# Starting bytes of the matmul operands in on-chip memory: weight sections, normalised tokens and inner feed-forward tiles apart instead of together

**Profile.** The page is one execution under the profiler, slowest core; times in us unless marked ns, Lnnn a source line. Parts: engine busy times, 40 slices in busy tenths (PEclk is TensorE's granted clock), DMA queues, the critical chain, the costliest instruction groups (busy, mean ns, idle before and its releaser), DMA issues.

```text
span 1715.0 us, 24468 instructions
## 1 busy us (share of the span) xinstructions
PE 1700.4 (99%) x9153; PEld 1427.0 (83%) x9153; DVE 1041.4 (61%) x1716; ACT 759.6 (44%) x1332; POOL 806.3 (47%) x617
## 2 busy tenths in 40 slices
PE   9999999999999999999999999999999999999999
PEld 7777788888888888888888888888888888887987
DVE  5877567555565963654575555678387844237752
ACT  4443644222223355653622222235544557667650
POOL 6635336555555463323365555652623235443342
PEclk9999999999999999999999999999999999999999
DMA  9735237444444243222364444442322223334522
GB/s 368 253 135 207 92 108 271 171 172 171 171 171 160 98 150 109 75 99 74 126 256 166 165 169 171 171 172 74 99 74 68 73 78 99 105 99 123 155 87 74
DMA packets 114828, 242.64 MB, mean 141 GB/s; under 512 B 6144, under 2 KB 27776, under 8 KB 114736
## 3 DMA queue, kind: packets, MB, share of 16 engines
q1 hardware_dynamic: 112560, 237.20, 40.1%
q10 hardware_dynamic: 2176, 4.19, 0.8%
HBM read 239.21 MB, written 2.16 MB: 141 GB/s over the span
## 4 chain that ended last, share of the span: by engine, by line
PE 91%; DMA 3%; DVE 2%; ACT 1%; POOL 1%; issue 1%; SPq 1%; POOLq 0%; DVEq 0%; ACTq 0%
PE bank L242 42%; PE bank L656 20%; PE bank L1657 5%; PE bank L1623 4%; PE bank L453 3%; PE bank L432 2%; PE bank L1625 2%; DMA ct<-cumd 2%; PE bank L1741 1%; PE bank L1729 1%; DMA ring_s<-in_ada_rows 1%; PE bank L2230 1%; PE bank L1705 1%; PE bank L416 1%; DVE fP L1834 1%
## 5 line engine op out<-in xcount | busy, mean ns | idle before, releaser
L2732 POOL TENSOR_TENSOR wsp<-raw,wsp 128x512 fp32r<-128x512 f32 x516 | 761.2, 1507 | 810.4 <-ACT wsp L197 810.4
L242 PE MATMUL bank<-xT,wsp 128*128 128x512 f32 x2016 | 464.9, 390 | 0.0
L242 PEld LDWEIGHTS bank<-xT,wsp 128*128 128x128 f32 x2016 | 377.8, 188 | 79.8 <-issue 0.9
L197 ACT ACTIVATE wsp<-raw 128x1024 fp32r<-128x1024 f32 x131 | 138.8, 1060 | 465.1 <-PE bank L656 240.3
L656 PE MATMUL bank<-wsp,hT 128*128 128x512 f32 x1344 | 308.2, 389 | 0.0
L242 PE MATMUL bank<-wsp,xT 128*128 128x512 f32 x1248 | 297.9, 394 | 0.6 <-DVE xT L523 0.3
L656 PEld LDWEIGHTS bank<-wsp,hT 128*128 128x128 f32 x1344 | 252.3, 188 | 52.3
L242 PEld LDWEIGHTS bank<-wsp,xT 128*128 128x128 f32 x1248 | 230.8, 188 | 52.6 <-issue 4.8
L874 DVE CUSTOM_DVE_ANT_0 ada_ring<-ada_ring,crow,cols 128x1024 f32<-128x1024 f32 x96 | 152.2, 1620 | 3.4 <-DMA ada_ring<-in_ada_rows 3.4
L200 ACT ACTIVATE wsp<-raw 128x1024 fp32r<-128x1024 f32 x131 | 137.3, 1048 | 0.0
L795 DVE TENSOR_TENSOR x<-bank,x 128x512 f32<-128x512 f32 x80 | 55.2, 690 | 110.5 <-PE bank L656 110.5
(11 more groups left out here) (350 smaller groups left out, 2218.0 us busy)
## 6 DMA issues: line engine op xcount, KB each, us to landing
raw<-in_ff_w SPq DMA_DIRECT2D x64, 1024.0 KB, 5.2
ada_ring<-in_ada_rows SPq DMA_DIRECT2D x96, 512.0 KB, 6.3
tok<-in_ada_rows SPq DMA_DIRECT2D x32, 512.0 KB, 5.1
raw<-in_odd_w_in SPq DMA_DIRECT2D x16, 1024.0 KB, 5.5
raw<-in_gla_w_in SPq DMA_DIRECT2D x12, 1024.0 KB, 6.5
raw<-in_att_w_in SPq DMA_DIRECT2D x12, 1024.0 KB, 5.3
raw<-in_even_w_in SPq DMA_DIRECT2D x12, 1024.0 KB, 5.2
ring_s<-in_ada_rows SPq DMA_DIRECT2D x16, 512.0 KB, 10.8
```

The source lines that it names most:

```text
L197: act.activation(home[:, 0, 0:HK // 2], raw[:, slot, 0:HK // 2], ACT.Copy).then_inc(hi_part, 1)
L242: mm = pe.matmul(out_ap, l, r, start=(start and a == b), stop=(stop and a == 1))
L2732: ins = pool.tensor_tensor(w[:, 1, k], raw[:, slot, k], w[:, 0, k].bitcast(F32), ALU.subtract)
```

**Starting point.**

- Median time of 2 runs: 1715.15 us (1714.37 to 1715.94)
- Span of the profiled execution: 1715.0 us
- TensorE busy, matmul: 1700.4 us (99%)
- TensorE busy, weight load: 1427.0 us (83%)
- VectorE / ScalarE / GpSimd busy: 1041.4 / 759.6 / 806.3 us
- Read from HBM: 239.21 MB

**Reference program.**

```python
def squared_relu_mlp(u, w1, w2):
    return jnp.square(jax.nn.relu(u @ w1)) @ w2

def first_block(x, c, w_ada, b_ada, ln_g, ln_b, ...):
    c_act = jax.nn.silu(c)
    for i in range(DEPTH):
        mods = jnp.split(c_act @ w_ada[i] + b_ada[i], 6, axis=-1)
        sh1, sc1, g1, sh2, sc2, g2 = [m[:, None, :] for m in mods]
        u = x * (1.0 + sc1) + sh1
        ...
        x = layer_norm(DEEPNORM_ALPHA * x + (1.0 + g1) * y, ln_g[i, 0], ln_b[i, 0])
        u = x * (1.0 + sc2) + sh2
        y = squared_relu_mlp(u, ff_w1[i], ff_w2[i])
        x = layer_norm(DEEPNORM_ALPHA * x + (1.0 + g2) * y, ln_g[i, 1], ln_b[i, 1])
    return x

def second_block(x, c, norm_g, ada_w, ada_b, ...):
    ...
    for l in range(DEPTH):
        ...
        h = rms_norm(x, norm_g[l]) * (1.0 + scale[:, None, :]) + shift[:, None, :]
        if l % 2 == 0:
            y = even_mixer(h, even_w_in[j], lower[l], hgrn_onorm_g[j], pool_w[j], pool_scale[j], even_w_out[j])
        else:
            y = odd_mixer(h, odd_w_in[j], fox_b_f[j], fox_qnorm_g[j], fox_knorm_g[j], odd_w_out[j])
        x = x + gate[:, None, :] * y
    return x
```

**Modification.** Sections get padding behind them. In a line of 512 bytes the four sections of `wsp` begin at bytes 128, 192, 256 and 320, where all began at 128; the two of `xT` at 384 and 416; the two of `hT` at 128 and 384 in the first layer, and at 128 and 224 in the second. `spare` grows by the bytes of the padding of `xT`. The tiles between `spare` and `line_pad` (`x`, `tok`, `cols`, `ident` and the small ones) begin 320 bytes later than before. `line_pad` grows by 192 bytes, so that what lies behind it begins 512 bytes later, at the same byte of a line as before. `h32` and `htmp`, behind `hT`, begin 512 bytes later again in the first layer, and 192 bytes later in the second. Instructions, their order and their semaphores are as before.

```diff
--- before.py
+++ after.py
@@ -59,11 +59,12 @@
         bank = [banks[:, i, :] for i in range(8)]
 
         raw = sb("raw", [P, 2, HK, COLS])
-        wsp = sb("wsp", [P, 2, 2, HK, COLS], F32R)
+        PAD_W, PAD_X, PAD_H = 16, 8, (64, 24)
+        wsp = sb("wsp", [P, 2, 2, HK * COLS + PAD_W], F32R)[:, :, :, 0:HK * COLS].rearrange("p s b (k n) -> p s b k n", n=COLS)
         x_ctx = ExitStack()
-        xT = sb("xT", [P, 2, KT, SEQ], F32R, where=x_ctx)
+        xT = sb("xT", [P, 2, KT * SEQ + PAD_X], F32R, where=x_ctx)[:, :, 0:KT * SEQ].rearrange("p a (k n) -> p a k n", n=SEQ)
         x_ctx.close()
-        spare = sb("spare", [P, 2 * KT, SEQ])
+        spare = sb("spare", [P, 2 * (KT * SEQ + PAD_X)])
         x = sb("x", [P, ST, D])
         tok = sb("tok", [P, ST, D])
         u32 = sb("u32", [P, 2, SEQ])
@@ -93,7 +94,7 @@
         ssq = sb("ssq", [P, ST])
         rms = sb("rms", [P, ST])
         w16 = sb("w16", [P, KT, GLA_R])
-        sb("line_pad", [P, 96])
+        sb("line_pad", [P, 96 + 48])
 
         first = ctx.enter_context(ExitStack())
         gate1 = sb("gate1", [P, D], where=first)
@@ -1019,7 +1020,7 @@
                 even_w = sb("even_w", [P, 2, HK, COLS], F32R, where=w_ctx)
                 w_ctx.close()
             ada_ring[l] = sb(f"ada_ring{l}", [P, RING, D], where=f_ctx)
-            hT[l] = sb(f"hT{l}", [P, 2, 4, SEQ], F32R, where=f_ctx)
+            hT[l] = sb(f"hT{l}", [P, 2, HK * SEQ + PAD_H[l]], F32R, where=f_ctx)[:, :, 0:HK * SEQ].rearrange("p a (k n) -> p a k n", n=SEQ)
             h32[l] = sb(f"h32_{l}", [P, 4, SEQ], where=f_ctx)
             htmp[l] = sb(f"htmp{l}", [P, 2, COLS], where=f_ctx)
             f_ctx.close()
```

**After the run.** New time over old: 1.0148, so slower.

The changed kernel takes 1740.99 us (1740.90 to 1741.09, 2 runs) against 1715.15 us: 25.8 us more, a ratio of 1.0148 (95% interval 1.0132 to 1.0165). Order and number of the instructions are the same.

What follows compares the result with a forecast made beforehand. The prediction took TensorE to bound the kernel; 2 ns off each of 5,400 wide matmuls, 11 us, against nothing added, took 1715 us to 1704 us, with 1674 to 1728 us in 8 of 10 cases.

Steps and rivals of the forecast that it cites:

- TensorE bounds the kernel: Whole kernel: TensorE is busy for 1700.4 of 1715.0 us, and 91% of the chain of waits is PE.
- only the pace of memory could act: Whole kernel: no instruction, transfer byte or semaphore changes, so only the pace of on-chip memory reads and writes can act.
- The term of 2 ns off each wide matmul: TensorE's 5,400 wide matmuls: spreading the sections eases colliding moving and weight reads, 2 ns each, 11 us gained.
- the pace hardly differs between pairs of tiles: TensorE's wide matmuls: similar pace across tile pairs speaks for a mostly fixed price, some 16 to 18 ns each.
- The strongest way to the other side: Wide matmuls: new starting bytes put reads in a worse phase, 3 ns more on 5,400, 16 us, ending at 1731 us.
- slower copies and subtractions would not reach the end: GpSimd (1507 ns) and VectorE (1458 ns) have idle time before them, so a few per cent would hardly reach the end.

**Why the prediction was wrong.**

The main cause of the measured outcome: an unbroken stream of matmuls of 512 columns runs at its best pace of 226.7 ns a matmul only where all its moving and stationary operands (the one streamed through TensorE, and the one loaded into it beforehand) begin at the same byte modulo 256. In the feed-forwards before, they all did. The change set them apart, and in the first feed-forward the unbroken stretches went to 232.9 ns (tokens by weights) and 231.7 ns (inner tiles by weights). The kernel took 25.8 us more, 1740.99 us against 1715.15. Three runs show it from both sides. With only the weights 128 bytes away from everything else the kernel took 1744.15 us, with only the weights 256 bytes away 1715.90 us, and with every tile 128 bytes later together 1715.66 us, against 1715 to 1716 us for the kernel before.

**That TensorE bounds the kernel, and that only the pace of memory could act: right.** TensorE's busy time grew by 26.3 us and the span by 24.4. The same instructions ran, at a full granted clock, and GpSimd and VectorE still had idle time before their groups.

**The term of 2 ns off each wide matmul, 11 us in all, on the ground that equal starting bytes may make the moving read and the weight read collide: wrong, and this is the step that failed.** The sign is the other way. Spreading cost 12.0 + 7.4 + 4.1 + 1.4 + 1.2 + 0.5 = 26.6 us over the six largest groups of 512 columns, 5,424 matmuls, or 4.9 ns each. The worst seen in an unbroken stretch was 233.3 ns, 16 cycles over the 544 of equal bytes. The Trainium skill, in "TensorE: Matmul & The Clock Gate", section "Back-to-back issue gap", gives N / 2.4 + 2.5 ns as the gap of an isolated matmul, an estimate of 215.8 ns for 512 columns, and about 131 ns a matmul for a stream in which each has its weight load. The best stretch here, in rounded float32 and with a weight load for each matmul, is 226.7 ns; it agrees with neither, and the measurement decides. Equal bytes were already the best of the layouts tried.

**That the pace hardly differs between pairs of tiles, so the price per matmul is mostly fixed, 16 to 18 ns: half right, and argued from rows that could not tell.** In the feed-forwards of the kernel before, all big operands begin at the same byte, so its rows had no contrast to show. 32 cycles beyond the columns stayed in every layout at equal bytes, and up to 16 more hung on the layout. The 16 to 18 ns, read from busy time over count, was also too large: in unbroken stretches it is 13.3 ns (226.7 - 213.3), and the same 13.3 ns at 256 columns, where 333 of the 384 steps before are 120 ns (106.7 for the columns). Part of the excess is that the last matmul of each piece counts with its whole 390 ns. The reading also passed over one of its own three groups of 512 columns, weights moving and tokens stationary, with 238.7 ns, or 25.4 over the columns. That group runs in many short streams, and after each start the steps are long before they settle at 226.7 ns: over its streams of 12 they average 236.0 ns before the change and 237.9 after. So a stream that has not settled has less to lose, which fits the group's loss of only 3.3 ns a matmul, where the other two lost 6.0 and 5.5.

**The strongest way to the other side, a worse phase at 3 ns a matmul, ending at 1731 us: the right direction with a cost that was too small.** The term measured 4.9 ns instead of 3, and the time was 1741 us. Its own 1731 us already lay above the forecast's upper end of 1728 us, and no row spoke for the gain rather than for the loss.

**That slower copies and subtractions would not reach the end: right.** The weight subtraction on GpSimd went from 1507 to 1508 ns and VectorE's low parts from 1458 to 1488 ns, with idle time before both.

Why the loss is not the sum of its parts: a product is three matmuls (high x high, high x low, low x high), and one differing section slows the neighbours too. With the weight sections together, the high tokens 256 bytes off them and the low tokens 32 bytes further, two of three matmuls had equal bytes modulo 256. Yet in the feed-forward's product of tokens and weights 96 matmuls took 22.24 us, against 21.76 with all equal and 22.39 with all unequal. The two well-placed matmuls took 230.6 and 231.6 ns there, the third 232.9. Setting the weight sections apart alone cost 25.4 us, setting tokens and inner tiles apart alone 20.6 us, and both together 25.8 us.

What stays open is the mechanism that makes 256 bytes the period, and why one matmul in three slows the other two. The runs show where the operands must begin, not which read waits for which: the profile gives the weight load 188 ns in fast and slow layouts alike. Whether the loss comes from the load running beside the moving read was not tried.

**What to carry to other kernels.**

Where TensorE streams wide float32-round matmuls with a weight load for each, lay out all operands of both kinds at the same byte modulo 256, and check it with the chain of waits in an unbroken stretch: 96 matmuls in 21.76 us here, 22.40 where they differ by as little as 32 bytes. It is shown here for 512 columns and long streams; short streams, of 12 matmuls say, gain less. Padding that sets sections apart to avoid a collision needs such a stretch as its proof, since a trace in which all operands are aligned alike holds no evidence for one. A tile added or grown between two operands can move one out of place unnoticed; 32 bytes between weights and the rest cost 1.8% of this kernel.

**What the runs showed of the hardware that was not expected.**

- The loss does not grow with the distance; what counts in the main is whether it is zero modulo 256 bytes. With 32 or 128 bytes between weights and the rest, 96 matmuls of the first feed-forward take 22.39 to 22.40 us, with 0 or 256 bytes 21.76 us. In the second feed-forward it is 22.40 us with 32 bytes and 22.30 with 128.
- The loss showed in the groups of 512 columns. The group of 384 matmuls with 256 columns took 48.0 us at equal bytes and 46.9 us at a distance of 32 bytes, slightly less.
- Even with equal bytes a stream of 512-column matmuls needs a start: the first step mostly takes 312 to 339 ns, the next ones 224 to 236, and the steady 226.7 ns comes in most streams within some ten matmuls.
- The absolute place is free: all operands at byte 256 instead of 128 gave the same time within 0.1%.
